# Attention of a two-layer backbone rewritten as 16 steps of two heads each

## What was changed

The 32 iterations become 16 written-out steps `u`, each with two heads and 128 queries. Their four score products take q and k straight from where they lie; the heads use different halves of the array's rows, and the scores of even steps go to `pg`, those of odd steps to `py` banks 0 and 1. VectorE adds the bias and takes the minimum of the negated scores in one instruction for each head, in PSUM; q was scaled by minus one eighth when it was evacuated. The turn is a matmul against a diagonal of reciprocals in place of a transpose, so the division is part of it. The weighing has the values as weights and the turned probabilities as the moving operand, the heads in different halves of the array's columns, and leaves the output transposed. The second head's turned probabilities are copied by VectorE. w_na is loaded and split before the attention, into tiles that are free then. The diff, cut to its core, with the engines in the order SyncE, GpSimd, ScalarE, VectorE, TensorE:

```diff
-        bias = (hidden[:, :, :, :].rearrange("p a t f -> p (a t) f"),
-                sl0[:, 0:1024].rearrange("p (i n) -> p i n", i=4))
-        prob = sl0[:, 2048:3072].rearrange("p (b n) -> p b n", b=2)
-        probT = sl0[:, 3072:4096].rearrange("p (b n) -> p b n", b=2)
-        o_nat = sl1[:, 0:2048].rearrange("p (a d) -> p a d", a=TT)
-        q_cur = sl1[:, 2048:2560].rearrange("p (b n) -> p b n", b=2)
-        k_cur = sl1[:, 2560:3584].rearrange("p (b n) -> p b n", b=2)
+        bias = sl0.rearrange("p (b i n) -> p b i n", b=2, i=4)
+        prob = (hidden[:, :, :, :].rearrange("p a t f -> p (a t f)").rearrange("p (h n) -> p h n", h=2),
+                sl1[:, 0:1024].rearrange("p (h n) -> p h n", h=2))
+        probT = sl1[:, 1024:3072].rearrange("p (u h n) -> p u h n", u=2, h=2)
+        diag = sl1[:, 3072:3584].rearrange("p (u h n) -> p u h n", u=2, h=2)
+        nmax, total, rinv = st[:, 12:16], st[:, 16:20], st[:, 20:24]
...
+        na_hi, na_lo = a_mix_hi, a_mix_lo
...
+        def score_bank(u, h):
+            return pg[:, h, :] if u % 2 == 0 else py[:, h, :]
...
+            for n in (10, 11):
+                load_cols(gu1(n), cols_of(w_na, 11 - n))
...
+            sp.wait_ge(gu_lo, C + 2 * (GU_L1 + 11))
+            for i in range(HEADS // 2):
+                if i >= 2:
+                    sp.wait_ge(t_s, C + 4 * (i - 1))
...
-            for n, spent in ((10, (t_pv, C + 2 * HEADS)), (11, (o_tr, C + 4))):
-                sp.wait_ge(*spent)
-                load_cols(gu1(n), cols_of(w_na, n - 10))
...
+                v = bias[:, i % 2, :, 0:T].rearrange("p i (r k) -> p i r k", k=GRID)
+                pool.tensor_tensor(v, wmask[:, None, None, :].to_broadcast([P, 4, 4, GRID]), v, ALU.subtract).then_inc(t_bias, 1)
...
+                           -HD ** -0.5 if u < 2 else 1.0)
...
+            act.wait_ge(d_used, C + FF0)
+            hi(gu1(10), na_hi)
+            act.wait_ge(gu_used, C + gu1(8).n + 1)
+            hi(gu1(11), hi_gu[:, 0, :, :])
...
-                act.activation(q_cur[:, b2, :], q_all[:, pair, :].rearrange("p o t -> p (o t)"), ACT.Copy)
-                act.activation(k_cur[:, b2, 0:T], k_lat[:, pair, :].rearrange("p o t -> p (o t)"), ACT.Copy)
-                act.activation(k_cur[:, b2, T:2 * T], k_ctx[:, pair, :].rearrange("p o t -> p (o t)"), ACT.Copy).then_inc(t_cur, 1)
...
+            def exps(u):
+                for h in range(2):
+                    act.wait_ge(t_s, C + 2 * u + h + 1)
+                    if u >= 2:
+                        act.wait_ge(t_tr, C + 2 * (u - 1))
+                    n = 2 * (u % 2) + h
+                    act.activation(prob[u % 2][:, h, :], score_bank(u, h), ACT.Exp, bias=nmax[:, n:n + 1], scale=-1.0,
+                                   accum_out=total[:, n:n + 1]).then_inc(t_e, 1)
+            def turned(u):
+                act.wait_ge(t_tr, C + 2 * u + 1)
+                if u >= 2:
+                    act.wait_ge(t_pv, C + u - 1)
+                act.activation(probT[:, u % 2, 0, :], ptr, ACT.Copy).then_inc(t_ptA, 1)
+            def outs(i):
+                act.wait_ge(t_pv, C + 2 * i + 2)
+                act.activation(a_hi[:, i, :], py[:, 2 + i % 2, 0:T], ACT.Copy).then_inc(o_hi, 1)
...
+            lo(gu1(10), (na_hi, na_lo))
+            lo(gu1(11), (hi_gu[:, 0, :, :], lo_gu[:, 0, :, :]))
+            gate_col(RES_ATT, 1, 0, 1)
...
+            def scores(u):
+                if u == 0:
+                    dve.wait_ge(t_zero, 2)
+                if u % 2 == 0:
+                    dve.wait_ge(t_bias, C + u // 2 + 1)
+                dve.wait_ge(t_qk, C + u + 1)
+                for h in range(2):
+                    n = 2 * (u % 2) + h
+                    dve.tensor_tensor_reduce(out=score_bank(u, h), in0=score_bank(u, h), in1=bias[:, u // 2 % 2, 2 * h + u % 2, :],
+                                             scale=1.0, scalar=3.0e38, op0=ALU.add, op1=ALU.min,
+                                             accum_out=nmax[:, n:n + 1]).then_inc(t_s, 1)
...
+            def weights(u):
+                n = 2 * (u % 2)
+                dve.wait_ge(t_e, C + 2 * u + 2)
+                dve.reciprocal(rinv[:, n:n + 2], total[:, n:n + 2])
                 dve.drain()
+                for h in range(2):
+                    ins = dve.tensor_scalar(diag[:, u % 2, h, :], ident[:, :], rinv[:, n + h:n + h + 1], None, ALU.mult)
+                ins.then_inc(t_dg, 1)
...
+                dve.tensor_copy(probT[:, u % 2, 1, :], pm).then_inc(t_ptB, 1)
...
+                dve.tensor_tensor(a_lo[:, i, :], py[:, 2 + i % 2, 0:T], a_hi[:, i, :].bitcast(F32), ALU.subtract).then_inc(o_lo, 1)
...
+            def score(u):
+                i, rows = u // 2, slice((u % 2) * P, (u % 2) * P + P)
+                if u >= 2:
+                    pe.wait_ge(t_e, C + 2 * (u - 1))
+                for half, keys in ((0, k_lat), (1, k_ctx)):
+                    for h in range(2):
+                        d = slice(HD * h, HD * h + HD)
+                        mm = pe.matmul(score_bank(u, h)[:, half * T:half * T + T], q_all[d, i, rows], keys[d, i, :],
+                                       start=True, stop=True)
+                mm.then_inc(t_qk, 1)
+            def turn(u):
+                pe.wait_ge(t_dg, C + u + 1)
+                for h in range(2):
+                    if u:
+                        pe.wait_ge(*((t_ptA, C + u), (t_ptB, C + u))[h])
+                    for kt in range(4):
+                        mm = pe.matmul((ptr, pm)[h][:, kt * P:kt * P + P], prob[u % 2][:, h, kt * P:kt * P + P], diag[:, u % 2, h, :],
+                                       start=True, stop=True)
+                    mm.then_inc(t_tr, 1)
...
+            def weigh(u):
+                i, cols_ = u // 2, slice((u % 2) * P, (u % 2) * P + P)
+                pe.wait_ge(t_ptA, C + u + 1)
+                pe.wait_ge(t_ptB, C + u + 1)
+                if i >= 2:
+                    pe.wait_ge(o_lo, C + i - 1)
                 for kt in range(4):
+                    for h in range(2):
+                        d = slice(HD * h, HD * h + HD)
+                        mm = pe.matmul(py[d, 2 + i % 2, cols_], v_all[:, kt, (2 * i + h) * HD:(2 * i + h) * HD + HD],
+                                       probT[:, u % 2, h, kt * P:kt * P + P], start=kt == 0, stop=kt == 3)
                 mm.then_inc(t_pv, 1)
...
+            score(0)
+            score(1)
+            for u in range(AT):
+                if u >= 2:
+                    weigh(u - 2)
+                if u + 2 < AT:
+                    score(u + 2)
+                turn(u)
+            weigh(AT - 2)
+            weigh(AT - 1)
...
             gate_rows(RES_ATT)
-            pe.wait_ge(o_lo, C + 4)
-            for k in range(2):
-                project_rows(gu1(10 + k), k, tile_done=k == 1)
+            project_rows(gu1(11), 0, cols_=lambda kt: (hi_gu[:, 0, kt, :], lo_gu[:, 0, kt, :]), halves=(o_lo, C + 1))
+            project_rows(gu1(10), 1, cols_=lambda kt: (na_hi[:, kt, :], na_lo[:, kt, :]), tile_done=True)
```

More of the change, by code:

```diff
@@ L263, in backbone @@
         v_ev = sem("v_ev", "act")
[L264 to L267, removed]
+        t_qk = sem("t_qk", "pe"); t_s = sem("t_s", "dve"); t_e = sem("t_e", "act"); t_dg = sem("t_dg", "dve")
+        t_tr = sem("t_tr", "pe"); t_ptA = sem("t_ptA", "act"); t_ptB = sem("t_ptB", "dve"); t_pv = sem("t_pv", "pe")
+        t_zero = sem("t_zero"); t_bias = sem("t_bias", "pool")
+        o_hi = sem("o_hi", "act"); o_lo = sem("o_lo", "dve")
         r_lg = sem("r_lg", "pe"); r_mx = sem("r_mx", "dve"); r_ex = sem("r_ex", "act")
@@ L278, in backbone @@
         T_L1 = 4
+        AT = HEADS
+        def score_bank(u, h):
+            return pg[:, h, :] if u % 2 == 0 else py[:, h, :]
         def run_steps(eng, steps, step, more=False):
@@ L290, in run_steps @@
                 step(n, None, more or n + 2 < steps, more or n + 1 < steps)
[L292 to L298, removed]
         def credits(eng, name):
@@ L398, in load_bias @@
                         for r2 in range(2):
[L399 to L413, removed]
-            for n, spent in ((10, (t_pv, C + 2 * HEADS)), (11, (o_tr, C + 4))):
-                sp.wait_ge(*spent)
-                load_cols(gu1(n), cols_of(w_na, n - 10))
+                            row = (2 * i + par) * NDR + WINR - 1 - (2 * qt + r2)
+                            sp.dma_start(bias[64 * r2:64 * r2 + 64, i % 2, 2 * par + qt, 0:T]
+                                         .rearrange("p (r k) -> p r k", k=GRID), zv[:, row:row + 4, :]).then_inc(bias_land[i % 2], 16)
+            sp.wait_ge(t_pv, C + AT)
             ge = we_gate[0].rearrange("e (k p) (j c) -> e j p k c", p=P, c=FS)
@@ L469, in _ @@
             pool.wait_ge(p_self, n)
-            pool.tensor_scalar(wmask[:, :], wmask[:, :], -1.0, 1e30, ALU.add, ALU.mult).then_inc(p_self, 1)
+            pool.tensor_scalar(wmask[:, :], wmask[:, :], -1.0, -1e30, ALU.add, ALU.mult).then_inc(p_self, 1)
             n += 1
```

(160 more changed lines are left out.)

26 lines of the change are left out of this document (1 added, 25 removed).

## What the kernel has to compute

```python
def neighbourhood_attention(q, k, v, kc, vc, rpb):
    ...
        s_loc = jnp.einsum('bjhd,brjchd->bhjrc', q_r, k_win).astype(jnp.float32) * scale + bias
        s_ctx = jnp.einsum('bjhd,bnhd->bhjn', q_r, kc).astype(jnp.float32) * scale
        logits = jnp.concatenate([s_loc.reshape(B_, H, GRID_W, n_loc), s_ctx], axis=-1)
        p = jax.nn.softmax(logits, axis=-1).astype(v.dtype)
        ...
        return (jnp.einsum('bhjrc,brjchd->bjhd', p_loc, v_win)
                + jnp.einsum('bhjn,bnhd->bjhd', p_ctx, vc))
...
y_lat = neighbourhood_attention(q, k, v, kc, vc, rpb[j]) @ w_out_na[j]
```

## Where the time went without the edit

| | before |
|---|---|
| median of 3 runs | 2167.08 us (2165.5 to 2169.37) |
| profiled execution, own time | 2169.96 us |
| its span in the profile | 2168.2 us |
| TensorE (PE) busy | 2056.1 us, 95% |
| VectorE (DVE) busy | 1480.5 us, 68% |
| ScalarE (ACT) busy | 1180.6 us, 54% |
| GpSimd (POOL) busy | 45.0 us, 2% |
| mean granted clock over the span | 0.944 |

### Profiler output for the unedited kernel

The page is one execution under the profiler, slowest core; times in us unless marked ns, Lnnn a source line. Parts: engine busy times, 40 slices in busy tenths (PEclk is TensorE's granted clock), DMA queues, the critical chain, the costliest instruction groups (busy, mean ns, idle before and its releaser), DMA issues.

```text
span 2168.2 us, 28272 instructions
## 1 busy us (share of the span) xinstructions
PE 2056.1 (95%) x9578; PEld 1634.8 (75%) x9578; DVE 1480.5 (68%) x1503; ACT 1180.6 (54%) x1098; POOL 45.0 (2%) x43
## 2 busy tenths in 40 slices
PE   4999999999999999967999999999999999999996
PEld 2777777777888956656777878788787878878784
DVE  4355544444554344457889888898988889888885
ACT  3133343434334333334767767676776767677673
POOL 0000210000000101000000000000000000000000
PEclk8999999999999955578999999999999999999998
DMA  9641897868534301245999999999999999999992
GB/s 317 233 156 59 295 309 265 289 217 273 190 117 156 98 20 29 63 169 171 366 337 339 366 319 366 317 366 347 338 366 318 367 315 368 346 337 368 323 368 93
DMA packets 419992, 566.75 MB, mean 261 GB/s; under 512 B 33378, under 2 KB 337184, under 8 KB 419936
## 3 DMA queue, kind: packets, MB, share of 16 engines
q1 hardware_dynamic: 418720, 561.95, 76.7%
q0 software_dynamic: 1216, 4.02, 0.5%
HBM read 560.87 MB, written 5.04 MB: 261 GB/s over the span
## 4 chain that ended last, share of the span: by engine, by line
PE 87%; DVE 4%; issue 3%; DMA 2%; ACT 1%; DVEq 1%; SPq 1%; POOL 0%; ACTq 0%; POOLq 0%
PE pg L1368 16%; PE pg L1370 16%; PE pg L1369 16%; PE py L1368 8%; PE py L1370 8%; PE py L1369 8%; PE pg L1652 3%; PE py L1667 2%; PE turn_mix L1356 2%; PE py L1727 2%; PE py L1756 1%; PE turn_mix L1659 1%; PE turn_mix L1456 1%; DVE lo_gu L836 1%; PE turn_mix L1363 1%
## 5 line engine op out<-in xcount | busy, mean ns | idle before, releaser
L836 DVE TENSOR_TENSOR lo_gu<-raw_gu,hi_gu 128x2048 fp32r<-128x2048 f32 x332 | 759.5, 2292 | 294.7 <-ACT hi_gu L519 290.9
L519 ACT ACTIVATE hi_gu<-raw_gu 128x2048 fp32r<-128x2048 f32 x332 | 633.0, 1912 | 137.3 <-DMA raw_gu<-in_w_ff_up_dram 73.6
L1368 PE MATMUL pg<-hi_gu,a_hi 128*128 128x512 f32 x1368 | 553.0, 404 | 7.1 <-DVE a_lo L887 2.9
L1370 PE MATMUL pg<-lo_gu,a_hi 128*128 128x512 f32 x1368 | 536.4, 392 | 0.0
L1369 PE MATMUL pg<-hi_gu,a_lo 128*128 128x512 f32 x1368 | 535.3, 391 | 0.0
L845 DVE TENSOR_TENSOR lo_d<-raw_d,hi_d 128x2048 fp32r<-128x2048 f32 x148 | 339.7, 2295 | 27.2 <-ACT hi_d L532 25.7
L532 ACT ACTIVATE hi_d<-raw_d 128x2048 fp32r<-128x2048 f32 x148 | 283.1, 1913 | 70.2 <-PE py L1370 69.7
L1368 PEld LDWEIGHTS pg<-hi_gu,a_hi 128*128 128x128 f32 x1368 | 258.0, 189 | 71.7 <-issue 19.2
L1370 PEld LDWEIGHTS pg<-lo_gu,a_hi 128*128 128x128 f32 x1368 | 257.8, 188 | 55.9
L1369 PEld LDWEIGHTS pg<-hi_gu,a_lo 128*128 128x128 f32 x1368 | 258.6, 189 | 51.3 <-issue 1.9
L1368 PE MATMUL py<-hi_d,hT 128*128 128x512 f32 x680 | 269.9, 397 | 13.0 <-DVE hT L951 12.9
(11 more groups left out here) (219 smaller groups left out, 1945.9 us busy)
## 6 DMA issues: line engine op xcount, KB each, us to landing
raw_gu<-in_we_gate_dram SPq DMA_DIRECT2D x252, 512.0 KB, 7.7
raw_gu<-in_we_up_dram SPq DMA_DIRECT2D x252, 512.0 KB, 8.9
raw_d<-in_we_down_dram SPq DMA_DIRECT2D x126, 1024.0 KB, 6.9
raw_gu<-in_w_mod_dram SPq DMA_DIRECT2D x96, 512.0 KB, 5.8
raw_gu<-in_w_ff_gate_dram SPq DMA_DIRECT2D x44, 512.0 KB, 7.7
raw_gu<-in_w_ff_up_dram SPq DMA_DIRECT2D x44, 512.0 KB, 8.6
raw_d<-in_w_ff_down_dram SPq DMA_DIRECT2D x22, 1024.0 KB, 10.4
raw_gu<-in_w_qkv_dram SPq DMA_DIRECT2D x40, 512.0 KB, 4.7
```

Source lines behind the costliest of these rows:

```text
L519: act.activation(hi_gu[:, u.slot, 4 * h:4 * h + 4, :], raw_gu[:, u.raw_slot, 4 * h:4 * h + 4, :], ACT.Copy).then_inc(gu_hi, 1)
L836: dve.tensor_tensor(lo_gu[:, u.slot, k, :], raw_gu[:, u.raw_slot, k, :], hi_gu[:, u.slot, k, :].bitcast(F32), ALU.subtract).then_inc(gu_lo, 1)
L1368: pe.matmul(dst, a[0], b[0], start=first, stop=False)
L1370: return pe.matmul(dst, a[0], b[1], start=False, stop=last)
```

## On the chip

Run time went down by 4.3%.

| | before | after |
|---|---|---|
| median, measured side by side | 2166.29 us (2164.97 to 2169.37) | 2073.61 us (2071.9 to 2076.89) |
| ratio | | 0.9572, 95% interval 0.9555 to 0.9589 |
| span in the profile | 2168.2 us | 2075.1 us |
| TensorE busy | 2056.1 us | 1966.8 us |
| mean granted clock | 0.944 | 0.978 |

What follows compares the result with a forecast made beforehand. TensorE was taken to bound the attention, at a granted clock of 0.51. Savings of 76 - 2 + 8, about 82 us, gave 2085 us; the stated prediction was 2087 us, range 2068 to 2136.

Steps and rivals of the forecast that it cites:

- TensorE bounds the attention: Attention before the change: TensorE busy for 147.63 of 151.00 us, VectorE and ScalarE with 65 and 50 us of work.
- The clock will rise: TensorE's granted clock in the attention, 0.51 before and almost all at 1.2 GHz, was expected to lift.
- the dense turns do it: Attention's diagonal turns, 8 real fp32 matmuls a step, were expected to lift the clock as the gather did.
- The heads overlap in the array's halves: Scores and weighing: about 4.0 and 3.5 us slow, 2.0 and 1.8 fast, near half if the halves overlap.
- a step of 4 to 5.7 us: New attention step, doing two old iterations' work (9.3 us), with the clock lifted and at least partial overlap.
- 75 was the term: Whole attention: 16 steps with the filling, about 75 us where 151 stood.
- 76 was forecast: Attention's saving in the forecast sum: 76 us.
- The turns cost about 1.9 us at the full clock: Diagonal turns in a step: from 1.8 to 3.5 us at the slow clock, about 1.9 at the fast one.
- The end gives 8 us: Behind the attention: w_na products start about 5 us after the loop's end instead of 13, 8 us less.
- The start may lose 2 us to the bias: Attention's start: the bias now loads behind w_na, which may cost 2 us.
- the terms add up to 2085 us: Whole kernel: 76 - 2 + 8, about 82 us less, gives 2085 us; 2087 was predicted.
- The strongest way to end slower: Attention: clock stays 1.2 GHz, heads don't overlap, step 11 us, attention about 180, time 2190 us; chance of slower 0.09.

## Looking back

### Why the prediction came out, and where its reasons did not

The forecast was 2087 us with a range of 2068 to 2136; the measured 2073.6 us lie in it, 13 us below the middle. The main cause of the result is TensorE's clock in the attention: its mean was 0.98 of 2.4 GHz where it had been 0.51. The second is the overlap of two heads in the array's halves, worth 37 us. What had kept the clock from coming back after the stalls at the attention's entry was the old loop's weighing, with 64 columns moved past each set of weights: with 128 columns and nothing else changed, the old loop ran at the full clock and the kernel took 2115.3 us, 51 us less than the 2166.4 beside it.

**TensorE bounds the attention: right.** It was busy for 148 of 151 us before and 66 of 71 after, with VectorE at 45.

**The clock will rise: right. That the dense turns do it: not borne out as a reason.** The prediction took the gather, a burst of full fp32 matmuls during which the clock had risen, as the model of the new turns. But with such turns put into the kernel of before, the clock stayed at 0.50 and the time rose to 2194.6 us, so they are not enough. With the new turns replaced by transposes the clock was full in all but some 7 us of the attention and the time fell to 2066.5 us, so they are not needed either. They may still help: in the changed kernel the clock came back 1.4 us into the first turns, 4.7 us ahead of the first weighing. With transposes and overlap it came back in the overlapped scores (769.7 us), with dense turns and the heads kept apart as the first turns ended (774.5 us), both ahead of the first weighing; with neither (2096.0 us) it came back only 1.5 us into the first weighing (779.2 us). These are single traces, which order the events and don't prove which caused the rise. So the new steps had several ways to the full clock, of which the forecast named one; that it came out was in part luck.

What kept the clock down in the loop of before is shown by one edit of the weighing: 128 columns in place of 64 past each set of weights brought the clock from 0.50 to 1.00 within 16 us of the loop's first scores. At the slow clock the old weighing's first record lasts 0.107 us to the next start, and the others, which follow a load of full weights, 0.213 us; with 128 columns all of them are 0.213 us apart. TensorE was marked busy without a gap, but by this comparison (an estimate) about half of the weighing's time moved no columns. The change makes the values the weights and moves 128 columns of probabilities, so it has the wide form by construction; no run has the new steps with a narrow weighing. Nor does the narrow form rule out the full clock: with the stalls at the entry filled, so that the old loop began at 1.00, the profiled execution kept it until about 1 us before the loop's end. The Trainium skill, page "TensorE: Matmul & The Clock Gate", Part 1, calls the low clock the default that activity releases. The traces agree in so far as the clock fell after stalls at the entry and came back under work. The busy row did not tell it: in the kernel of before, TensorE was busy for 139.4 of 140 us at 0.50:

```profile
770.00:910.00 140.00, 139.39 (x425) 90.72 (x426) 60.11 (x178) 45.78 (x109) 14.13 (x6) 0.50 0.11 23
```

**The heads overlap in the array's halves: right.** "At least partial overlap" and a step of 4 to 5.7 us were forecast. The overlap is nearly complete: 4.07 us a step, and with a wait that keeps the heads apart 6.39 us and 2110.9 us, 37 us more. The Trainium skill, same page, Part 3, says that matmuls in different row groups run at the same time with starts about 4 ns apart; the trace has the second head's starts 6 ns behind the first's in the scores. With 16 steps at 4.07 us, which are 65 us, and the filling, the attention took 71.3 us, where 75 was the term. Against before that is 78.9 us saved where 76 was forecast.

**The turns cost about 1.9 us at the full clock: right.** They took 1.98 us a step; as transposes, without the division, they took 1.0 and the kernel 7 us less. The full clock was there without them, so for the clock this cost buys nothing that the run with transposes lacked; what it buys is the division.

**The end gives 8 us: too small.** The first product with w_na started 11.1 us sooner after the last weighing, and the products then ran at the full clock from the start, 2.8 us more, which the forecast had left out. Put back alone, the late load and split cost 12.8 us, so the term was mis-sized by 5 to 6. This is the largest part of the 13 us by which the middle missed. The others are the 3 us of the attention, 1.4 at the start, 0.9 behind the norm, and 2 because the terms add up to 2085 us while 2087 was stated.

**The start may lose 2 us to the bias: too large, and the bias wasn't the reason.** The first scores start 0.6 us later (762.2 for 761.6). The bias was ready at 759.6 us, before them. TensorE's idle time in front of them went from 3.08 to 1.97 us, as it no longer waits for q and k to be copied, but the products ahead of that ended 1.7 us later.

**The strongest way to end slower, both heads apart and the clock at 1.2 GHz, didn't occur.** Even with the heads kept apart the clock came back.

Taken one at a time, the wide weighing in the old loop (51 us), the overlap (37) and the early w_na (13), less the 7 that dense turns cost, come to about 94 us beside the 93 measured. They were measured in different kernels and needn't add up, so this is a check of size only.

What stays open: the changed kernel wins the clock back within 3 to 4 us of losing it, before its first weighing, and the old loop with wide weighing needed about 14. In the new steps several features can do it, and no run separates the scores' part. Nor was it found why the old loop, with the stalls at its entry filled, took 2113 to 2117 us in two executions (mean clock 0.98) and 2160 to 2163 in two (0.95).

### What to carry to other kernels

A TensorE row that is busy without a gap can hide a clock at half speed and an array that waits for weights: read the granted clock of the stretch first, then compare a matmul's pace with its columns. Where a product moves few columns past each set of full weights, try swapping the operands or widening the moving one: in the old loop that alone was worth 51 us. Two half-array products on different rows or columns can share the array (37 us here); placing them next to each other in the program was worth 6 of that. What a stage behind needs from memory is best brought and split before the stage that blocks its buffers.

### What the runs showed of the hardware

- The granted clock stayed at 0.50 for 157 us (763.4 to 920.4 us) in the loop of before, although TensorE was busy for 139.4 of the 140 us from 770 us on. In the same loop with 128 moving columns in one of its three products it was 1.00 from 777.5 us to the loop's end.
- With the stalls at the loop's entry filled, the same program took 2113 to 2117 us in two executions, at a mean clock of 0.98, and 2160 to 2163 us in two, at 0.95: two levels, and nothing between.
- TensorE starts matmuls out of program order when they use another half of the array. With the program's order head 0, head 0, head 1, head 1 (each matmul two records) head 1's first record started 14 ns after head 0's first. The Trainium skill, page "TensorE: Matmul & The Clock Gate", Part 3, says that matmuls start strictly in program order; this trace shows otherwise, and the measurement decides. In the weighing, with four matmuls of a head in a row, head 1 began 0.49 us behind, after five records of head 0. How far ahead a matmul can be taken was not tested.
- At the slow clock, records with 128 x 128 weights start 0.213 us apart, whether 64 columns move (the old weighing from its second record on), or 128 (the gather, and the wide weighing).
- At the full clock eight fp32 matmuls of 128 columns with 128 x 128 weights (two records each, 0.112 us apart) take 1.98 us from the start of the group to the next, and eight transposes of the same size (one record each, 0.109 us apart) take 1.03.
